# Gathering the lower expert rows ahead of the last tiles' store, into a place of their own

### What is the reference?

```python
def grouped_moe(h, router_w, router_b, w_gate, w_up, w_down):
    ...
    best_group = jnp.argmax(group_score, axis=-1)
    in_group = jnp.take_along_axis(sel, best_group[:, None, None], axis=1)[:, 0]
    _, top_idx = lax.top_k(in_group, TOP_K)
    expert_idx = best_group[:, None] * EXPERTS_PER_GROUP + top_idx
    w = jnp.take_along_axis(scores, expert_idx, axis=-1)
    w = w / jnp.sum(w, axis=-1, keepdims=True)
    gates = jnp.sum(jax.nn.one_hot(expert_idx, N_EXPERTS, dtype=jnp.float32) * w[..., None], axis=1)
    out = jnp.zeros_like(h)
    for e in range(N_EXPERTS):
        a = jax.nn.silu(h @ w_gate[e]) * (h @ w_up[e])
        out = out + gates[:, e:e + 1] * (a @ w_down[e])
    return out

def trunk_layer(x, xc, ...):
    hx = rms_norm(x, norm1_g) * (1 + sc1) + sh1      # first step of the next layer
    hc = rms_norm(xc, norm1_g) * (1 + csc1) + csh1
    ...
    y = grouped_moe(tokens, router_w, router_b, w_gate, w_up, w_down)
    x = x + g2 * y[:b_ * n].reshape(b_, n, d)        # image tokens
    xc = xc + cg2 * y[b_ * n:].reshape(b_, L, d)     # context tokens
```

### What was edited?

The lower rows get a place of their own, `ylow(t)`, in the ring's second slot. Pool gathers those of the image's tiles as soon as all tiles but the last two are stored, ahead of its part of the last store; the remaining gathers follow that store in the order upper 0, upper 1, lower 2, upper 2, lower 3, upper 3. VectorE weights and adds the image's lower rows (`add_lower`) before it waits for the upper ones, and `scale_low` is left for the two context tiles alone, both ahead of the square of tile 0 in ScalarE's order, each behind `s_ylowc` at 64, which counts two stores (32) and both context gathers (32).

```diff
                 return qkbuf[:, 1536 + 1024 * k:2560 + 1024 * k]
             a = 4096 + 1024 * (2 * t + k)
             return big[:, a:a + 1024]
+
+        def ylow(t):
+
+            return slot(1, KD * (W_C + KV2) + 1024 * t, 1024)
         rt0 = 8192
...
         s_ch = sem('s_dve_tile_chain')
         s_g2q = sem('s_g2_quarters')
         s_g2 = Stage(sem("s_g2"), 32)
-        s_yg = [Stage(sem(f"s_ygather_{t}"), 32) for t in range(NALL)]
-        s_yg0 = sem("s_last_rows_then_first_gather")
-        s_yl = Stage(sem("s_ylow_scaled"), 4)
+        s_ylow = [sem(f"s_lower_rows_gathered_{t}") for t in range(NX)]
+        s_ylowc = sem("s_last_rows_stored_then_lower_of_context")
+        s_yup = [sem(f"s_upper_rows_gathered_{t}") for t in range(NALL)]
+        s_yl = Stage(sem("s_ylow_scaled"), 2)
         s_comb = Stage(sem("s_combined"), 4)
         s_fg = sem('s_final_g')
         s_ssf = sem('s_ss_final')
...
                                            hsort[bass.ds((n * 2 + (AHEAD + i)) * SLOTS, SLOTS), q * Q:(q + 1) * Q]).then_inc(s_hrow[i], 16)
                 load_rows(pool, l + 1)
                 load_small(pool, l + 1)
+                def gather_lower(t):
+
+                    pool.indirect_dma_start(
+                        out=ylow(t), out_offset=None, in_=ysort,
+                        in_offset=bass.IndirectOffsetOnAxis(ap=posi[:, 0, t:t + 1].bitcast(U32), axis=0)).then_inc(s_ylow[t] if t < NX else s_ylowc, 16)
+
+                def gather_upper(t):
+
+                    pool.indirect_dma_start(
+                        out=ybuf2(t, 1), out_offset=None, in_=ysort,
+                        in_offset=bass.IndirectOffsetOnAxis(ap=posi[:, 1, t:t + 1].bitcast(U32), axis=0)).then_inc(s_yup[t], 16)
+
+                for i in range(2):
+                    pool.wait_ge(s_yd[i], pairs * 64 + 64)
+                pl.passed()
+                for t in range(NX):
+                    gather_lower(t)
                 pool.wait_ge(s_y[l], pairs * 2 + 5)
                 for q in range(2, AHEAD):
-                    pool.dma_start(ysort[bass.ds((pairs * 2 + 3) * SLOTS, SLOTS), q * Q:(q + 1) * Q], ysb[1][q * SLOTS:(q + 1) * SLOTS, :]).then_inc(s_yg0, 16)
+                    pool.dma_start(ysort[bass.ds((pairs * 2 + 3) * SLOTS, SLOTS), q * Q:(q + 1) * Q], ysb[1][q * SLOTS:(q + 1) * SLOTS, :]).then_inc(s_ylowc, 16)
                 for i in range(2):
                     pool.wait_ge(s_yd[i], pairs * 64 + (128 if i == 0 else 96))
-                pool.wait_ge(s_yg0, 32)
-                pool.sem_inc(s_pool_passed, 1)
+                pool.wait_ge(s_ylowc, 32)
+                pl.passed()
                 for t in range(NT[l]):
-                    for k in range(2):
-                        pool.indirect_dma_start(
-                            out=ybuf2(t, k), out_offset=None, in_=ysort,
-                            in_offset=bass.IndirectOffsetOnAxis(ap=posi[:, k, t:t + 1].bitcast(U32), axis=0)
-                        ).then_inc(s_yg0 if (t, k) == (0, 0) else s_yg[t].sem, 16)
+                    if t >= NX:
+                        gather_lower(t)
+                    gather_upper(t)
             for t in range(NX):
                 pool.wait_ge(s_ssf, t + 1)
                 inv_root(st[:, 1, t:t + 1], st[:, 0, t:t + 1], D).then_inc(s_rf, 1)
...
             def scale_low(l, t):
-                act.wait_ge(s_yg[t].sem, s_yg[t].at(l, 32))
-                nc.scalar.activation(ybuf2(t, 0), ybuf2(t, 0), ACT.Copy, scale=wtk[:, 0, t:t + 1]).then_inc(s_yl.sem, 1)
+                act.wait_ge(s_ylowc, 64)
+                nc.scalar.activation(ylow(t), ylow(t), ACT.Copy, scale=wtk[:, 0, t:t + 1]).then_inc(s_yl.sem, 1)
             act.wait_ge(s_sctz, 1)
             act.wait_ge(s_ctp, 1)
...
                         act.wait_ge(s_ta.sem, s_ta.at(l, 2 * (t - 1)))
                     nc.scalar.activation(hr(l, t % 2), xres[:, t, :], ACT.Square, accum_out=st[:, 0, t:t + 1]).then_inc(s_ss.sem, 1)
                     if l > 0 and t == 0:
-                        scale_low(l - 1, 2)
                         act.wait_ge(s_cols.sem, s_cols.at(l, 1))
                         columns1(l, 0)
-                    elif l > 0 and t == 1:
-                        scale_low(l - 1, 3)
-                    elif t >= 1:
+                    elif t >= 1 and (l == 0 or t >= 2):
                         columns1(l, t - 1)
                 columns1(l, NALL - 1)
                 if l == 0:
...
                 act.wait_ge(s_y[l], pairs * 2 + 5)
                 for q in range(2):
                     act.dma_start(ysort[bass.ds((pairs * 2 + 3) * SLOTS, SLOTS), q * Q:(q + 1) * Q], ysb[1][q * SLOTS:(q + 1) * SLOTS, :]).then_inc(s_yd[1], 16)
-                scale_low(l, 1)
+                for t in range(NX, NT[l]):
+                    scale_low(l, t)
             l = DEPTH - 1
             for t in range(NX):
                 act.wait_ge(s_sum, total + 1)
...
             def combine(l, t):
-                lo, hi = ybuf2(t, 0), ybuf2(t, 1)
+                lo, hi = ylow(t), ybuf2(t, 1)
                 g2 = vbuf[:, :] if t < NX else ybuf[:, :]
-                if t == 0:
-                    dve.wait_ge(s_yg0, 48)
-                    link(V.scalar_tensor_tensor(out=lo, in0=lo, scalar=wtk[:, 0, t:t + 1], in1=g2, op0=ALU.mult, op1=ALU.mult))
-                    link(V.tensor_tensor(xres[:, t, :], xres[:, t, :], lo, ALU.add))
-                    dve.wait_ge(s_yg[t].sem, s_yg[t].at(l, 16))
+                dve.wait_ge(s_yup[t], 16)
+                if t < NX:
                     link(V.scalar_tensor_tensor(out=hi, in0=hi, scalar=wtk[:, 1, t:t + 1], in1=g2, op0=ALU.mult, op1=ALU.mult))
+                    if t % 2 == 1:
+                        columns1(l + 1, t // 2)
                     V.tensor_tensor(xres[:, t, :], xres[:, t, :], hi, ALU.add).then_inc(s_comb.sem, 1)
                     dve.wait_ge(s_comb.sem, s_comb.at(l, t + 1))
                     return
-                dve.wait_ge(s_yg[t].sem, s_yg[t].at(l, 32))
-                dve.wait_ge(s_yl.sem, s_yl.at(l, t))
+                dve.wait_ge(s_yl.sem, s_yl.at(l, t - NX + 1))
                 link(V.scalar_tensor_tensor(out=lo, in0=hi, scalar=wtk[:, 1, t:t + 1], in1=lo, op0=ALU.mult, op1=ALU.add))
                 if l + 1 < DEPTH and t % 2 == 1:
                     columns1(l + 1, t // 2)
                 link(V.tensor_tensor(lo, lo, g2, ALU.mult))
                 V.tensor_tensor(xres[:, t, :], xres[:, t, :], lo, ALU.add).then_inc(s_comb.sem, 1)
                 dve.wait_ge(s_comb.sem, s_comb.at(l, t + 1))
+
+            def add_lower(l, t):
+
+                dve.wait_ge(s_ylow[t], 16)
+                link(V.scalar_tensor_tensor(out=ylow(t), in0=ylow(t), scalar=wtk[:, 0, t:t + 1], in1=vbuf[:, :], op0=ALU.mult, op1=ALU.mult))
+                link(V.tensor_tensor(xres[:, t, :], xres[:, t, :], ylow(t), ALU.add))
             for l in range(DEPTH):
                 J = proj_jobs(l)
...
                     layer_columns(l + 1)
                     w_s_and_sink(l + 1)
                 dve.wait_ge(s_g2.sem, s_g2.at(l, 16 * (NT[l] // 2)))
+                for t in range(NX):
+                    add_lower(l, t)
                 for t in range(NT[l]):
                     combine(l, t)
                     if l + 1 < DEPTH:
```

More of the change, by code:

```diff
@@ L110, in link, with passed @@
         self.eng.wait_ge(self.sem, self.inc(ins))
+    def passed(self):
+        self.eng.sem_inc(self.sem, 1)
+        self.n += 1
 def hybrid_trunk(nc, x, c, ctx, c_ctx, w_mod, b_mod, norm1_g, norm2_g, w_in, gmlp_g, w_s, b_s,
@@ L473, in hybrid_trunk @@
         s_pl = sem("s_pool_chain")
-        s_passed, s_pool_passed = sem("s_passed"), sem("s_pool_passed")
         s_dv = sem("s_dve_chain")
```

### Where does the old version spend its time?

How to read it: one execution, slowest core, us unless ns; L and a number is a source line. 1 busy time by engine, 2 the same in 40 slices (tenths; PEclk the granted TensorE clock), 3 DMA queues, 4 the chain that set the end, 5 groups by cost and what they waited for, 6 DMA issues and landing times.

```text
span 981.6 us, 22337 instructions
## 1 busy us (share of the span) xinstructions
PE 830.5 (85%) x8859; PEld 485.7 (49%) x8859; DVE 406.2 (41%) x893; ACT 159.5 (16%) x384; POOL 151.3 (15%) x284
## 2 busy tenths in 40 slices
PE   4699999888996889999896671999887899998674
PEld 2236633555444446657463441587544455654332
DVE  2132722676545423333231124641834655553223
ACT  3201100454013011111010011311512000000001
POOL 2302100001402334433231234000000000000000
PEclk9799999999997799999997886899998899999778
DMA  9999997534998899999999995296076799999995
GB/s 355 348 390 374 349 366 285 230 100 163 382 413 311 338 343 398 391 397 385 384 394 402 399 381 199 89 340 257 1 290 256 293 419 420 420 419 399 418 412 235
DMA packets 82359, 322.56 MB, mean 329 GB/s; under 512 B 10688, under 2 KB 28320, under 8 KB 57712
## 3 DMA queue, kind: packets, MB, share of 16 engines
q1 hardware_dynamic: 62544, 288.42, 75.3%
q0 software_dynamic: 12160, 27.89, 8.0%
q10 hardware_dynamic: 7584, 5.19, 1.8%
HBM read 297.27 MB, written 24.28 MB: 328 GB/s over the span
## 4 chain that ended last, share of the span: by engine, by line
DMA 46%; PE 41%; DVE 7%; issue 3%; ACT 2%; POOL 1%; SPq 0%; DVEq 0%; POOLq 0%; ACTq 0%
DMA weight_ring<-in_w_up_dram 19%; DMA weight_ring<-in_w_gate_dram 18%; PE bank2to L1374 9%; DMA weight_ring<-in_w_mod_dram 5%; PE bank2to L1252 5%; PE bank L1255 4%; PE bank2to L1255 4%; PE bank L1465 4%; PE bank L1252 4%; PE bank2to L1155 2%; DVE score_max L1791 2%; DMA weight_ring<-in_w_in_dram 1%; DMA h_by_expert<-q_k_transposed,slot_numbers 1%; PE bank L1477 1%; PE bank L1327 1%
## 5 line engine op out<-in xcount | busy, mean ns | idle before, releaser
L1465 PE MATMUL bank<-weight_ring,qk_tokens 128*32 128x256 f32 x3824 | 250.9, 406 | 59.5 <-DMA weight_ring<-in_w_up_dram 54.3
L1465 PEld LDWEIGHTS bank<-weight_ring,qk_tokens 128*32 128x32 f32 x3824 | 145.2, 116 | 147.4 <-issue 86.3
L881 POOL DMA_DIRECT2D qk_tokens<-h_by_expert x144 | 71.6, 497 | 161.2 <-DVE qk_tokens L2040 132.3
L1374 PE MATMUL bank2to<-weight_ring 128*128 128x512 f32 x192 | 83.9, 595 | 2.9 <-DVE weight_ring L1819 2.9
L1093 ACT ACTIVATE qk_tokens<-bank 64x256 f32<-64x256 f32 x62 | 23.3, 375 | 374.2 <-PE bank L1465 374.2
L2040 DVE STREAM_TRANSPOSE qk_tokens<-qk_tokens 128x256 f32<-128x256 f32 x36 | 23.6, 655 | 142.6 <-PE bank L1465 132.2
L1477 PE MATMUL bank2to<-weight_ring,qk_tokens 128*32 128x256 f32 x1280 | 79.3, 385 | 1.0 <-DVE qk_tokens L2053 1.0
L818 POOL TENSOR_SCALAR row_stats<-row_stats 128x1 f32<-128x1 f32 x22 | 4.7, 214 | 436.2 <-ACT weight_ring L1136 224.1
L2048 DVE TENSOR_TENSOR qk_tokens<-qk_tokens,bank 64x256 f32<-64x256 f32 x62 | 26.2, 423 | 102.8 <-ACT qk_tokens L1093 101.5
L2053 DVE STREAM_TRANSPOSE qk_tokens<-qk_tokens 64x128 f32<-64x128 f32 x124 | 51.1, 412 | 27.8 <-PE bank2to L1477 26.1
L1477 PEld LDWEIGHTS bank2to<-weight_ring,qk_tokens 128*32 128x32 f32 x1280 | 48.0, 113 | 25.6 <-issue 2.8
(11 more groups left out here) (277 smaller groups left out, 918.3 us busy)
## 6 DMA issues: line engine op xcount, KB each, us to landing
weight_ring<-in_w_down_dram SPq DMA_DIRECT2D x64, 1024.0 KB, 7.6
weight_ring<-in_w_up_dram SPq DMA_DIRECT2D x63, 1024.0 KB, 8.5
weight_ring<-in_w_gate_dram SPq DMA_DIRECT2D x60, 1024.0 KB, 8.4
weight_ring<-in_w_mod_dram SPq DMA_DIRECT2D x24, 2048.0 KB, 10.1
weight_ring<-in_w_in_dram SPq DMA_DIRECT2D x12, 1024.0 KB, 9.1
h_by_expert<-qk_tokens POOLq DMA_DIRECT2D x17, 512.0 KB, 16.4
weight_ring<-in_w_out_dram SPq DMA_DIRECT2D x4, 2048.0 KB, 11.7
y_by_expert<-qk_tokens ACTq DMA_DIRECT2D x158, 32.0 KB, 5.9
```

Of the source, the lines that this page charges most:

```text
L881: pool.dma_start(hrow[i][q * SLOTS:(q + 1) * SLOTS, :], hsort[bass.ds((n * 2 + (AHEAD + i)) * SLOTS, SLOTS), q * Q:(q + 1) * Q]).then_inc( ...
L1374: mm = pe.matmul(pb[2 + n % 2][:, :], mixt(l)[:, k, t * P:(t + 1) * P], wout(l)[:, hf, k, :], start=(k == 0), stop=(k == KD - 1))
L1465: mm = pe.matmul(gate_bank(l)[32 * g:32 * g + 32, 0:Q].rearrange("p (c f) -> p c f", c=2), hTe[:, k * SLOTS:(k + 1) * SLOTS], w.rearrange( ...
```

### How long did it take before?

| | us |
|---|---|
| time, median of 3 runs (lowest to highest) | 981.01 (980.45 to 983.0) |
| span of the profiled execution | 981.6 |
| busy in it: TensorE matmul | 830.5 (85%) |
| VectorE | 406.2 (41%) |
| ScalarE | 159.5 (16%) |
| Pool | 151.3 (15%) |

### Faster or slower?

Change in run time: +0.63%.

The changed kernel took 988.47 us (median of 9 runs, 984.31 to 990.4) against 981.17 us for the kernel before (9 runs, 980.45 to 983.91). The ratio is 1.0063, with a 95% interval of 1.0045 to 1.0082, so it is slower by 4.4 to 8.0 us. Its profiled execution took 984.72 us, with a span of 983.1 us.

The account below looks back on a forecast made before the run. Between the layers everything waits for one chain: last stores landing, Pool's gathers, ScalarE's square, TensorE's projection. 981.0 + 2.6 (square later with unchanged batch start) + 1.6 (batch late) = 985.2 us, range 982.0 to 988.0.

Parts of the forecast that it names:

- Tile 0 would be ready sooner, and the square would not profit: Between the layers: first combined tile ready at about 603 us, but ScalarE's square waits for two scalings, until 609.5.
- The fifth gather would land 11.3 us after the batch starts: Between the layers: fifth gather lands near 607.2 us, two scalings end at 609.5, 2.6 us later than 606.96.
- The batch would start 0 to 3 us late, 1.6 likeliest: Pool's gathers after the last stores: early gathers hold Pool to about 593.5 us, delaying the start 0 to 3 us.
- The store would be held by standing behind a megabyte of gathered rows in Pool's queue: Pool's own last stores queue behind early gathered rows, whose first part took 4.6 us to land; part of the delay.
- TensorE would absorb nothing: Second layer from its first projection: TensorE runs without a gap after its start, so the whole shift reaches the time.

Follow-up runs that it names:

- second execution: The changed kernel run again with no edit, profiled a second time; 986.94 us, ratio 1.0037 to the kernel before.

### Why was the prediction right in direction and mechanism, and short in one term?

The main cause of the slowdown is the order of ScalarE's program. The change gathers the image's lower rows early and has VectorE add them, so that the first tile of the residual is complete sooner, at 602.31 us. But it also puts ScalarE's scalings of both context tiles ahead of the square of that tile, and both wait for the last of the context's lower rows. The square, which sums the tile's squares and on which the next projection depends, starts at 608.77 us: a finished tile waits 6.46 us for an engine that is itself waiting for other data. With the scalings put back behind the squares, each waiting for its own tile's rows, the kernel took 980.75 us instead of 986.94, 0.28% less than the kernel before (interval 0.07 to 0.50%). With only these scalings moved ahead in the kernel before, it took 989.27 us against 983.34.

Point by point, where "the batch" is the row of gathers that Pool starts when the last store has landed, and "the copy" is VectorE's last one of the first layer's expert work:

- *Tile 0 would be ready sooner, and the square would not profit.* Right. The forecast had it ready at about 603 and the square at 609.5, some 6.5 us behind. In the trace, 6.46 us lie between them.
- *The fifth gather would land 11.3 us after the batch starts (607.2 − 595.86), and two scalings of 1.15 us would follow.* Right: 11.38 us, and 2.09 us from landing to square. This term, by which the square would be later with an unchanged start of the batch, was forecast as 2.6 us. It measured 2.47 us: the gather that is waited for lands 1.43 us later in the batch, and the second scaling takes 1.04 us.
- *The batch would start 0 to 3 us late, 1.6 likeliest.* Right in mechanism, too small. The batch started 6.74 us behind the copy, in a second execution 8.33 us, against 4.38 before: 2.36 and 3.95 us late. Part is Pool, which is still issuing the second early gather when the last tile is ready: its two stores start 1.78 us behind the copy instead of 1.18. Most is the store's landing, 3.55 us in place of 1.72, and 4.27 us in the second execution.
- *The store would be held by standing behind a megabyte of gathered rows in Pool's queue.* That step of the argument was not borne out. With the whole last store issued from ScalarE instead, landing took 3.81 us and the batch started 6.63 us behind the copy. What the slow stores share are the early gathers in flight at the same time: the store landed in 3.55 to 4.27 us in the four executions with them, and in 1.72 and 1.71 us in the two without. That the DMA engines they share are the way in which the gathers slow it is argued from this, and not shown. The Trainium skill states it as a rule ("DMA: Bandwidth & Descriptors", section "Issuing engines are not separate DMA queues"): transfers started by ScalarE, SyncE or Pool run on the same 16 DMA engines and interleave. The traces fit it, with 3.81 us on one queue and 3.55 us on the other, but show no single engine's work.
- *TensorE would absorb nothing, so the time would be 985.2 us, 982.0 to 988.0.* Nothing was absorbed: from the first projection matmul to the end the kernel before took 368.05 us and the changed one 367.64 and 368.74. The first comparison measured 988.47 us, just past the range, a second one 986.94 us (kernel before 983.34), or 4.4 to 8.0 and 2.0 to 5.3 us more than the kernel before by their intervals. 4.2 was forecast. The mis-sized term is the batch's lateness, 1.6 forecast against 2.4 to 4.0 measured. It covers 0.8 to 2.4 us of what the first comparison has above the forecast (7.3 against 4.2 us); the rest stays open, since no trace of the changed kernel was taken in an execution as slow as 988.47 us.

How the late batch and the order share the loss depends on which is undone first. In the changed kernel the lateness is 2.36 of the 4.83 us more that the first trace shows between copy and projection, and 3.95 of 6.19 us in the second. Once the scalings stand behind the squares, a batch that is 2.75 us late (7.13 us behind the copy) no longer keeps the kernel from beating the one before. Two things make up for it: tile 0 is complete 7.40 us behind the batch's start instead of 9.75, by the early additions, and the square no longer stands behind the scaling of tile 1, which had held it back by 1.25 us in the kernel before. The early additions alone, worth 2.35 us, would not have covered the lateness. What moving that one scaling behind the square would bring to the kernel before was not run. No run had early gathers and a batch on time, so the worth of that stays open.

### What carries over to other kernels?

Each engine works in program order, so an instruction that waits for late data holds everything behind it, also what is ready; here a finished tile was held for 6.46 us. Before moving work "ahead", list for each engine what each instruction waits for, and keep the instruction that the next stage hangs on in front of those that wait longer. And a transfer moved to an earlier time is not free because its place looked idle: ask which short transfer, with somebody waiting for it, is in flight just then; here it took 3.55 us instead of 1.72.

### What did the runs show of the hardware?

In these runs a small store that somebody waits for landed much more slowly beside large gathers. Two stores of 32 KB from Pool landed 1.72 and 1.71 us after the second issue in the two kernels without early gathers (in the kernel before, the DMA engines were busy 21% of the time from 592.7 to 595.0 us), and 3.55, 4.27 and 4.13 us with two gathers of 128 rows of 4 KB in flight (in the changed kernel's first trace, 69% from 590.3 to 594.5 us). The wait was thus uneven from execution to execution, and so was the start of everything behind it.

The first projection's 16 matmuls on tile 0 took from 8.88 to 10.03 us in the six traces, though they are the same instructions. TensorE had been idle for 17 to 24 us before the second layer's first transposes, and its granted clock is 0.50 of full speed, its lower level, from 600 us up to the first of these matmuls in both the kernel before and the changed one. It comes back within the 16: from their second one on they start 0.85 us apart until then and 0.43 us apart afterwards, and where that happens differs, after 3.6 to 5.9 us. So up to 1.15 us between two executions at such a boundary is the clock's, not the change's.
